# Setting a stage's semaphores back to zero on five engines instead of one

### Which function is being tuned?

```python
for l in range(DEPTH):                       # DEPTH = 2, x is (1, 2048, 1024)
    h = _rmsnorm(x, norm_w[l])
    proj = jnp.einsum('btd,dc->btc', h, w_in[l])
    dn_qkv, dn_z, dn_b, dn_a, at_q, at_k, at_v, at_z = jnp.split(proj, splits, axis=-1)
    y_dn = _deltanet_branch(dn_qkv, dn_z, dn_b, dn_a, conv_w[l], a_log[l], dt_bias[l], dn_norm_w[l])
    y_at = _attention_branch(at_q, at_k, at_v, at_z, q_norm_w[l], k_norm_w[l], row, col)
    y = jnp.concatenate([y_dn, y_at], axis=-1)
    x = x + jnp.einsum('btc,cd->btd', y, w_out[l])
return _rmsnorm(x, final_norm_w)
```

### What was edited?

The clears of a stage go in turn to SyncE, VectorE, ScalarE, GpSimd and TensorE, each engine getting every fifth semaphore. The barrier behind them stays, and nothing else is touched.

```diff
     with ExitStack() as stack:
         sems = {n: stack.enter_context(nc.semaphore(n)) for n in names.split()}
         yield sems
-        for s in sems.values():
-            nc.sync.sem_clear(s)
+        engines = (nc.sync, nc.vector, nc.scalar, nc.gpsimd, nc.tensor)
+        for n, s in enumerate(sems.values()):
+            engines[n % len(engines)].sem_clear(s)
         nc.all_engine_barrier()
```

### What did one profiled run look like?

How to read it: one execution, slowest core, us unless ns; L and a number is a source line. 1 busy time by engine, 2 the same in 40 slices (tenths; PEclk the granted TensorE clock), 3 DMA queues, 4 the chain that set the end, 5 groups by cost and what they waited for, 6 DMA issues and landing times. The chain is left out here.

```text
span 4621.6 us, 57733 instructions
## 1 busy us (share of the span) xinstructions
PE 4030.5 (87%) x19861; PEld 3100.3 (67%) x19861; DVE 2625.3 (57%) x3180; ACT 1865.6 (40%) x2592; POOL 716.0 (15%) x764
## 2 busy tenths in 40 slices
PE   3999997569979999987879999856997999999693
PEld 2788884369946666656758888725995666666473
DVE  5543003457768888874255400045676888888532
ACT  3221111235447777761132211112453777777310
POOL 0011101378500000000000110035862000000000
PEclk9999998789979999998989999968997999999896
DMA  6111113744520000016231111265455000000635
GB/s 238 62 69 68 55 68 133 174 116 137 148 66 24 23 23 23 23 45 207 105 127 69 55 68 68 83 174 136 122 158 118 23 23 23 23 23 16 169 143 193
DMA packets 327392, 418.00 MB, mean 90 GB/s; under 512 B 112496, under 2 KB 262372, under 8 KB 300076
## 3 DMA queue, kind: packets, MB, share of 16 engines
q1 hardware_dynamic: 322880, 386.57, 27.1%
q10 hardware_dynamic: 4352, 29.36, 2.4%
HBM read 267.95 MB, written 147.91 MB: 90 GB/s over the span
## 5 line engine op out<-in xcount | busy, mean ns | idle before, releaser
L1660 DVE TENSOR_REDUCE att_sb_part<-att_banks 128x1 f32<-128x512 f32 x1024 | 679.6, 685 | 165.7 <-PE att_banks L1561 157.1
L1648 ACT ACTIVATE att_sb_probs<-att_banks 128x1024 f32<-128x1024 f32 x512 | 525.0, 1025 | 445.9 <-PE att_banks L1579 445.7
L1678 DVE TENSOR_TENSOR att_sb_p_lo<-att_sb_probs,att_sb_p_hi 128x1024 fp32r<-128x1024 f32 x512 | 623.5, 1218 | 20.1 <-ACT att_sb_p_hi L1652 18.0
L1652 ACT ACTIVATE att_sb_p_hi<-att_sb_probs 128x1024 fp32r<-128x1024 f32 x512 | 543.3, 1061 | 16.2
L254 PE MATMUL proj_banks<-proj_sb_h_hi,proj_sb_w_hi 128*128 128x512 f32 x1600 | 518.9, 405 | 6.2 <-DVE proj_sb_w_lo L376 6.2
L254 PE MATMUL proj_banks<-proj_sb_h_lo,proj_sb_w_hi 128*128 128x512 f32 x1600 | 516.0, 404 | 0.0
L254 PE MATMUL proj_banks<-proj_sb_h_hi,proj_sb_w_lo 128*128 128x512 f32 x1600 | 515.9, 404 | 0.0
L1561 PE MATMUL att_banks<-att_sb_k,att_sb_q 128*128 128x512 f32 x1024 | 402.5, 424 | 44.2 <-DMA att_sb_q<-att_q 34.7
L376 DVE TENSOR_TENSOR proj_sb_w_lo<-proj_sb_w_raw,proj_sb_w_hi 128x1024 fp32r<-128x1024 f32 x52 | 69.2, 1330 | 640.5 <-ACT proj_sb_w_hi L312 640.5
L1578 PE MATMUL att_banks<-att_sb_q,att_sb_k 128*128 128x512 f32 x1024 | 411.9, 402 | 15.5 <-DVE att_sb_v_lo L1717 15.5
L996 PE MATMUL dn_banks<-dn_sb_room 128*128 128x128 f32 x3072 | 379.1, 283 | 50.5 <-DMA dn_sb_room<-proj 22.5
(11 more groups left out here) (221 smaller groups left out, 5690.5 us busy)
## 6 DMA issues: line engine op xcount, KB each, us to landing
proj<-proj_sb_out SPq DMA_DIRECT2D x52, 1024.0 KB, 4.4
dn_sb_kq<-proj SPq DMA_DIRECT2D x64, 512.0 KB, 5.2
proj_sb_w_raw<-in_w_in SPq DMA_DIRECT2D x52, 516.0 KB, 5.2
dn_sb_room<-proj SPq DMA_DIRECT2D x32, 768.0 KB, 5.1
att_sb_q<-att_q SPq DMA_DIRECT2D x64, 256.0 KB, 2.9
out_sb_x<-x_res SPq DMA_DIRECT2D x16, 1024.0 KB, 6.7
x_res<-out_sb_x SPq DMA_DIRECT2D x16, 1024.0 KB, 4.2
out_sb_w_raw<-in_w_out SPq DMA_DIRECT2D x24, 512.0 KB, 4.9
```

The source lines that it names most:

```text
L1648: nc.scalar.activation(probs[:, pair % 2], ps[:, 2 * (pair % 2):2 * (pair % 2) + 2, :], ACT.Exp, scale=SCALE).then_inc(s["exp_done"], 1)
L1652: nc.scalar.activation(p_hi[:, pair % SLOTS], probs[:, pair % 2], ACT.Copy).then_inc(s["hi_done"], 1)
L1660: nc.vector.tensor_reduce(part[:, w // NQ, w % NQ:w % NQ + 1], ps[:, 4 + w % 2, :], AX.X, ALU.max) \
L1678: nc.vector.tensor_tensor(p_lo[:, pair % SLOTS], probs[:, pair % 2], p_hi[:, pair % SLOTS].bitcast(F32), ALU.subtract).then_inc(s["lo_done ...
```

### How fast was the old version?

| | before |
|---|---|
| median of 3 runs | 4617.97 us (4616.08 to 4618.16) |
| the profiled execution's own time | 4623.46 us |
| its span | 4621.6 us |
| PE busy | 4030.5 us (87%) |
| DVE busy | 2625.3 us (57%) |
| ACT busy | 1865.6 us (40%) |
| POOL busy | 716.0 us (15%) |
| granted TensorE clock, mean | 0.933 |

### What did the forecast say?

TensorE bounds the kernel as a whole, but at stage ends all engines wait for SyncE's clears. 18.9 us saved, less 2 us for late starts and slower TensorE, gave 17 us less: 4601 us, range 4597 to 4608 us.

### Did it help?

The edit hardly moved the run time (-0.2%).

The kernel went from 4619.58 us to 4611.52 us (medians of 20 executions each). The ratio is 0.998, with a 95% interval of 0.9973 to 0.9988: 5.5 to 12.5 us less. Forecast were 4601 us and 17 us less, so the direction was right and the size about twice too large.

A forecast was written before the change was run, and what follows sets the result against it.

The forecast's parts named there:

- The clears lie on the path: At stage ends all engines wait at the barrier while SyncE clears; no next-stage work overlaps; 436 clears cost about 24 us.
- The price of a clear on SyncE: Behind the DeltaNet a clear costs its pitch, 4.6 us over 83 steps or 55 ns, not its 25 ns.
- The price on the other engines: At the 16 stage ends five engines clear independently at SyncE's pitch; 341 steps of 55 ns go away, 18.9 us.
- a later start: The other engines reach the point of clearing up to 0.1 us after SyncE; over 16 ends about 1 us back.
- a slower TensorE: TensorE's barrier semaphore instruction takes 51 ns against 17; 34 ns more on up to 95 clears loses 2 to 3 us.
- The whole gain reaches the end: Work behind the barriers is unchanged and starts as they open, so the 17 us gain should reach the end whole.
- The rival, that clears queue at one shared place and slow one another: Clears from five engines slow to say 60 ns each, costing 2 us, ending at 4620 us; within 0.2% had chance 0.12.

### Why was the prediction right in direction and wrong in size?

The forecast was 4601 us, 17 us less than before; measured were 4611.52 us against 4619.58 us, ratio 0.998 (0.9973 to 0.9988).

**The clears lie on the path: right.** The forecast read from the trace that four engines stand at the barrier while SyncE clears, and that the next stage starts as soon as it opens. With one instruction for each run of consecutive semaphore numbers, 24 clears instead of 436, the stage ends (first clear to the opening of the barrier, 16 of them) shrank by 21.5 us and the kernel by 0.49% (0.35 to 0.63%), 16 to 29 us. With all clears on TensorE the ends grew by 28.3 us and the kernel by 28 us.

**The price of a clear on SyncE: right.** 55 ns from one start to the next was read from the rows, not the 25 ns of the record. That made 24 us for all, and the ends measure 26.85 us with their barriers. The Trainium skill ("Perfetto Trace Analysis", Sequencer-only Instruction) says that the profiler reports only the execution of such an instruction, from its start to its end, while fetch, decode and the semaphore update lie outside it. The trace agrees: 25 ns are in the record and 30 ns between two records.

**The price on the other engines: this step failed.** The forecast let all five engines clear at SyncE's pace, 341 steps of 55 ns (4.6 us over 83 steps) or 18.9 us, and took off only 2 us for a later start and a slower TensorE. Behind the first DeltaNet TensorE's 16 clears took 1.8 us, 123 ns from one to the next, and VectorE's 17 took 1.4 us, 84 ns, where SyncE's 17 took 0.9 us, 56 ns. TensorE comes to the barrier last in 14 of the 16 stage ends, so it sets their length. The ends came to 14.72 us, 12.1 less than before and not 17. This is the main cause of the measured outcome: the kernel is faster because the stage ends on the path were cut from 26.85 to 14.72 us, and they shrank no further because TensorE pays twice SyncE's price for a clear. Two runs show it. With all clears on TensorE it kept 118 ns a clear with nobody beside it, so this is no crowding. With the clears dealt to SyncE, ScalarE and GpSimd only, the ends were 13.86 us, shorter than with five, although the longest shares add up to 151 clears and not 95.

The hint was there and was undersized: TensorE's semaphore instruction in the barrier lasts 51 ns against 17 for SyncE. From it the forecast took 34 ns more for a clear; with 118 ns against 55 it was about 63 ns more. For TensorE's 81 clears that is 5 us, where the forecast had 2 to 3 us at most, another 1 us for the late start, and entered 2 for both together.

**The whole gain reaches the end: this step is in doubt, and what would have broken it stays open.** The ends account for 5 of the 9 us that were missing from the forecast gain; by the medians the other 4 were lost in the stage bodies, the time outside the ends. The ratio leaves 5.5 to 12.5 us, and the 12.1 us of the ends lie just inside. But a second set of executions of the same kernel gave 0.9982 (0.9973 to 0.9991); an estimate from both sets together, each weighted by its interval, is 6 to 11.5 us. And with the clears dealt to SyncE, ScalarE and GpSimd the kernel saved 1.8 to 10.2 us where its ends shrank by 13.0. So part of the saving seems to be lost in the stage bodies when the clears are dealt out; with one clear for each run of numbers, all on SyncE, 16 to 29 us were saved where the ends shrank by 21.5, which shows no loss but does not exclude one of 5 us. The traces cannot say where it goes. In eight of them the bodies add up to between 4584.4 and 4604.4 us; two traces of the same program with five engines differ by 10 us there, and two with SyncE alone by 10 as well. A part of that scatter is the granted clock: the same eight matmuls took 3.67 us at a clock of 1.00 in one execution and 5.09 us at 0.71 in another, and the token-table stage took 106.7 to 112.4 us. Another part is not: the last norm, which has no matmul, took 60.1 us in one trace of the kernel before and 54.6 us in another, and the DeltaNet 426 to 427 us before and 430 us after at the same clock of 0.92. Whether dealing the clears out lengthens such stretches, or something else does, is not settled. A kernel in which SyncE clears everything and two others clear a third each beside it had ends 0.5 us longer than before and a ratio of 1.0002 (0.9991 to 1.0013), which neither shows such a loss nor excludes one below 6 us.

**The rival, that clears queue at one shared place and slow one another: wrong for five engines.** SyncE kept 56 ns a clear with four others clearing beside it, and TensorE 116 or 117 ns in nearly all steps.

**The range** of 4597 to 4608 us was too narrow. It allowed for the slower TensorE only by a few us, and not at all for stage bodies that scatter by several us between executions of one kernel; the 20 executions after the change run from 4599.1 to 4625.53 us.

### What carries over to other kernels?

When work at a barrier is dealt out to several engines, price it for each engine, because the dearest sets the end: by share times pace, TensorE should get the fewest clears or none. Better still, need fewer instructions; one clear for a run of consecutive semaphores saved 21.5 us of stage ends where five engines saved 12.1. For a gain of some us in 4600, measure the changed stretches in the traces, where they repeat within 0.1 us, as well as the span, which moved by 10 us without any change. But do not stop there: the stretches that were not changed may give some of the gain back, and only many executions tell.

### What did the runs show of the hardware that was not expected?

A semaphore clear costs 55 to 56 ns from start to start on SyncE, 65 on ScalarE, 64 on GpSimd, 84 on VectorE and 117 to 118 on TensorE, single longer steps left out; their records last 25, 39, 38, 54 and 56 ns. Single steps can be far longer: SyncE had one of 0.4 us in the middle of 28 clears when three engines cleared. One instruction that clears a run of numbers is far cheaper than its parts: the two that cleared 84 semaphores lasted 39 and 173 ns. And the granted clock in a stage with many short pauses differs between the two layers of one execution (0.62 and 0.64), which goes with 3.6 us in 110.
